# Half A's feed-forward with its row factor on the results, and half B's convolution shared by three engines

## What was changed

**Half A's feed-forward** takes the form of half B's. The operand is the trunk times the gain, written to `Sh[LB]` and `Sl[LB]`, which pw1 no longer needs; ScalarE writes the high part and VectorE the low part as each pw2 result lands. `sum_up` moves behind the first block, the reciprocal into VectorE's first step beside the feed-forward. Line for line the pair becomes half B's: t1 on VectorE, Silu on ScalarE, t3 and the product on VectorE.

**Half B's convolution** is shared as half A's is: of 31 taps VectorE keeps 17 (in PSUM banks 6 and 7, then an add), ScalarE forms 14 products, GpSimd adds them, VectorE joins. A chunk takes six blocks (`BLOCKS_PER_CHUNK`), the eight chunks blocks 0 to 47, and the last join stands at block 50. A chunk's join is the eleventh of the next chunk's VectorE steps. The mean of a chunk stands five blocks behind its last block. The buffers lie in `Sh[LA]` and `Sl[LA]`, which now are free; so the convolution waits for pw2 of half A to end (`x_ok`). GpSimd's new adds stand behind its adds of half A's squares and ahead of its scaling of attention's weights.

The core of the diff, in the order constants, GpSimd, ScalarE, VectorE, TensorE:

```diff
-F0A = Ffn(0, (LA,), (8, 7, 7), PW2A + KC, 5 * KC, 0, 0, 0, True)
+F0A = Ffn(0, (LA,), (8, 7, 7), PW2A + KC, 5 * KC, 0, 0, 0)
+SHARE_B = 14
-CONV_OPS = CW + 1
-STEPS = 5
-MEAN_LAG = 2
+BLOCKS_PER_CHUNK = 6
+CONV_OPS = on_vector(LB, 0) + 2
+JOIN_SLOT = 10
+LAST_JOIN_AT, MEAN_LAG = KC * BLOCKS_PER_CHUNK + 2, 5
...
+            def chunk_sums(hf, n):
+                o, second, products = (cvB[:, n, :], cgB[n % 2][:, :], tapB) if hf else \
+                    (cvA[:, n, :], cg[n % 2][:, :], tap)
+                for i in range(2, shared(hf, n)):
+                    dst = second if i % 2 else o
+                    pool.wait_ge(p_ok, products_before(hf, n) + i + 1)
+                    if i >= 4:
+                        pool.wait_ge(cg_s, sums_before(hf, n) + i - 3)
+                    pool.tensor_tensor(dst, dst, products[:, tap_turn(hf, n, i) % TAP_BUFS, :], ALU.add) \
+                        .then_inc(cg_s, 1)
+                pool.wait_ge(cg_s, sums_before(hf, n) + shared(hf, n) - 2)
+                pool.tensor_tensor(o, o, second, ALU.add).then_inc(cg_ok, 1)
+            for n in range(KC):
+                chunk_sums(LB, n)
...
             for n in range(KC):
                 hi(PW2A + n + 2)
+                act.wait_ge(x_ok, n + 1)
+                act.activation(by_block(Sh[:, LB, n, :]), X(n, LA), ACT.Copy,
+                               scale=col("ffn_norm_g", n)).then_inc(s_hi, 1)
                 squares(SUM_F0A, n, X(n, LA), x_ok, n + 1)
+            hi(F0A.block0 + 2)
             act.activation(spare, eps, ACT.Sqrt)
             root(1, LA, SUM_F0A)
-            for n in range(KC):
-                act.wait_ge(fx_ok, n + 1)
-                act.activation(Sh[:, LA, n, :], tmp[:, n % 4, :], ACT.Copy, scale=col("ffn_norm_g", n)).then_inc(s_hi, 1)
...
             def beside_f0a(i):
+                if i < KC * BLOCKS_PER_CHUNK:
+                    n, part = divmod(i, BLOCKS_PER_CHUNK)
+                    taps(n, SHARE_B * part // BLOCKS_PER_CHUNK, SHARE_B * (part + 1) // BLOCKS_PER_CHUNK, LB)
...
             for n in range(KC):
                 lo(PW2A + n + 2)
                 pw2_out(LA, n)
+                if n:
+                    operand_low(OP_F0A * KC + n - 1, LA, n - 1, col("ffn_norm_g", n - 1), LB)
                 if n >= 2:
                     add_square(SUM_F0A, n - 1)
+            operand_low(OP_F0A * KC + KC - 1, LA, KC - 1, col("ffn_norm_g", KC - 1), LB)
             add_square(SUM_F0A, KC - 1)
-            recip(1, LA)
-            dve.wait_ge(rstd_ok, 2)
-            for n in range(KC + 2):
...
-                        if what == "w1" and not f.scaled:
+                        if what == "w1":
                             dve.wait_ge(mm, f.result0 + r + 1)
                             dve.tensor_tensor(plain, ps[:, bank, :], rstd[:, hf, :], ALU.mult).then_inc(t1_ok, 1)
-                        elif what == "w3" and f.scaled:
-                            dve.wait_ge(mm, f.result0 + r + 1)
-                            dve.wait_ge(silu_ok, h + 1)
-                            dve.tensor_tensor(gated, ps[:, bank, :], plain, ALU.mult).then_inc(g_ok, 1)
...
             def beside_f0a(i):
-                for s in range(STEPS * i, min(STEPS * (i + 1), KC * CONV_OPS)):
-                    conv(LB, *divmod(s, CONV_OPS))
+                if i < KC * BLOCKS_PER_CHUNK:
+                    n, part = divmod(i, BLOCKS_PER_CHUNK)
+                    for s in range(CONV_OPS * part // BLOCKS_PER_CHUNK, CONV_OPS * (part + 1) // BLOCKS_PER_CHUNK):
+                        if s != JOIN_SLOT:
+                            conv(LB, n, s - (s > JOIN_SLOT))
+                        elif n:
+                            join(n - 1, LB)
+                if i == LAST_JOIN_AT:
+                    join(KC - 1, LB)
+                if i == 0:
+                    recip(1, LA)
+                    dve.wait_ge(rstd_ok, 2)
...
-            sum_up(SUM_F0A)
...
             def beside_f0a(i):
+                if i == 0:
+                    sum_up(SUM_F0A)
                 for n in range(KC):
-                    if i == -(-CONV_OPS * (n + 1) // STEPS) + MEAN_LAG:
+                    if i == BLOCKS_PER_CHUNK * (n + 1) + MEAN_LAG:
                         mean(LB, n)
```

More of the change, by code:

```diff
@@ L49 @@
     added0: int
-    scaled: bool
     tail: bool = False
@@ L520, in trunk @@
         tap = at("tap", [P, TAP_BUFS, HT], F32, G_AT + 39 * KB)
+        tapB = at("tapB", [P, TAP_BUFS, HT], F32, S_AT)
+        cgB = [at(f"cgB{r}", [P, HT], F32, S_AT + (6 + 2 * r) * KB) for r in range(2)]
+        partB = [at(f"partB{r}", [P, HT], F32, S_AT + (10 + 2 * r) * KB) for r in range(2)]
         cacc = at("cacc", [P, HT], F32, RSTD_AT + 2 * KB)
@@ L1075, in att_passed @@
                 pool.tensor_tensor(raw[b % 2][:, :, :], raw[b % 2][:, :, :], g, ALU.mult).then_inc(raw_ok, 1)
-            for n in range(KC):
[L1078 to L1086, removed]
+            def chunk_sums(hf, n):
[10 more added lines that the diff above has]
+                pool.tensor_tensor(o, o, second, ALU.add).then_inc(cg_ok, 1)
+            for n in range(KC):
+                chunk_sums(LA, n)
             for m, n in enumerate(SQUARES_G):
@@ L1205, in pad, with taps @@
                 act.activation(upB[:, n, 0:PAD], upA[:, n, HT:UP], ACT.Copy).then_inc(pad_ok, 1)
-            def taps(n, i0, i1):
+            def taps(n, i0, i1, hf=LA):
+                o, second, products, up = (cvB, cgB, tapB, upB) if hf else (cvA, cg, tap, upA)
                 for i in range(i0, i1):
-                    j = CW - SHARE[n] + i
+                    j = on_vector(hf, n) + i
                     wj = dw[:, j * KC + n:j * KC + n + 1]
-                    if i == 0:
+                    if i == 0 and hf:
+                        act.wait_ge(x_ok, KC)
+                        act.wait_ge(pad_ok, n + 1)
+                    elif i == 0:
                         act.wait_ge(u_ok, pair(n, LA) + 1)
@@ L1790, in conv @@
                     dve.wait_ge(pad_ok if hf else zero_ok, n + 1 if hf else 1)
+                    if hf and n == 0:
+                        dve.wait_ge(x_ok, KC)
                     if hf or n:
@@ L1801, in conv, with join @@
                     dve.wait_ge(conv_s, before + i - 1)
-                    last = not hf and i == (w - 1) // 2 * 2
+                    last = i == (w - 1) // 2 * 2
                     if last and n >= 2:
-                        dve.wait_ge(cv_ok, n - 1)
+                        dve.wait_ge(cv_ok, KC * hf + n - 1)
                     dve.scalar_tensor_tensor(part if last else dst, src, wj, dst, ALU.mult, ALU.add).then_inc(conv_s, 1)
[L1807 to L1811, removed]
+            def join(n, hf=LA):
+                o = (cvB if hf else cvA)[:, n, :]
+                dve.wait_ge(conv_s, vector_before(hf, n) + on_vector(hf, n) + 1)
+                dve.wait_ge(cg_ok, KC * hf + n + 1)
+                dve.tensor_tensor(o, o, parts[hf][n % 2], ALU.add).then_inc(cv_ok, 1)
             lo(2)
```

98 lines of the change are left out of this document (39 added, 59 removed).

## The computation

```python
def rmsnorm(x, g):
    y = x * lax.rsqrt(jnp.mean(x * x, axis=-1, keepdims=True) + EPS)
    return y * g

def conformer_conv(h, ...):
    u = h @ pw1_w + pw1_b
    a, gate = jnp.split(u, 2, axis=-1)
    u = a * jax.nn.sigmoid(gate)
    u = depthwise_causal_conv(u, dw_w, width=31) + dw_b
    u = jax.nn.silu(layernorm(u, ln_g, ln_b))
    return u @ pw2_w + pw2_b

def swiglu(h, w1, w3, w2):
    return (jax.nn.silu(h @ w1) * (h @ w3)) @ w2

x = x + conformer_conv(rmsnorm(x, conv_norm_g), ...)
x = x + swiglu(rmsnorm(x, ffn_norm_g[0]), ffn_w1[0], ffn_w3[0], ffn_w2[0])
```

## The kernel as it stood

| what | us |
|---|---|
| median of 3 runs | 2276.29 (2276.28 to 2277.24) |
| the profiled execution | 2277.93 |
| its span, first to last instruction | 2276.1 |
| TensorE busy | 2221.5 (98%) |
| VectorE busy | 1650.2 (72%) |
| ScalarE busy | 962.5 (42%) |
| GpSimd busy | 200.5 (9%) |

### Its profile

One profiled execution on the slowest core, in us unless ns is written; L12 is line 12 of the kernel. 1 busy time (PEld: TensorE's weight loads), 2 busy tenths in 40 slices (PEclk: granted clock), 3 DMA queues, 4 the chain that ended last, 5 costly groups with the idle time before them and its releaser, 6 DMA issues.

```text
span 2276.1 us, 27823 instructions
## 1 busy us (share of the span) xinstructions
PE 2221.5 (98%) x10457; PEld 1811.7 (80%) x10457; DVE 1650.2 (72%) x2556; ACT 962.5 (42%) x1676; POOL 200.5 (9%) x148
## 2 busy tenths in 40 slices
PE   8998899999999999999999999999999999999998
PEld 6876688888888888887777777778788888887887
DVE  7799699899556534445677777774878988887875
ACT  7666432222344422233455555654633232325443
POOL 1885000000000000002111111000000000000000
PEclk9999999999999999999999999999999999999999
DMA  4121233323333333332111111121122333339542
GB/s 154 38 56 47 83 93 101 94 85 101 94 98 96 98 93 98 95 98 66 38 38 38 38 38 38 54 63 52 41 80 88 104 105 102 107 97 323 195 158 107
DMA packets 291826, 204.22 MB, mean 90 GB/s; under 512 B 9109, under 2 KB 258286, under 8 KB 291694
## 3 DMA queue, kind: packets, MB, share of 16 engines
q1 hardware_dynamic: 291694, 202.46, 29.1%
HBM read 176.47 MB, written 25.95 MB: 89 GB/s over the span
## 4 chain that ended last, share of the span: by engine, by line
PE 89%; DVE 6%; ACT 2%; issue 1%; DMA 0%; SPq 0%; POOL 0%; DVEq 0%; ACTq 0%; POOLq 0%
PE ps L2485 28%; PE ps L2487 27%; PE ps L2486 27%; PE ps L2617 3%; PE ps L2466 3%; DVE ps L1805 2%; DVE sc L2083 1%; DVE Wl L1718 0%; ACT sc L1443 0%; PE ps L2538 0%; DVE Sl L1998 0%; DVE rstd L1731 0%; PE ps L2545 0%; DMA raw<-in_pw_w_dram 0%; ACT cvA L1306 0%
## 5 line engine op out<-in xcount | busy, mean ns | idle before, releaser
L2485 PE MATMUL ps<-Sh,Wl 128*128 128x512 f32 x1616 | 656.0, 406 | 16.2 <-DVE Sl L1920 7.1
L2487 PE MATMUL ps<-Sh,Wh 128*128 128x512 f32 x1616 | 632.5, 391 | 0.0
L2486 PE MATMUL ps<-Sl,Wh 128*128 128x512 f32 x1616 | 631.5, 391 | 0.0
L2485 PEld LDWEIGHTS ps<-Sh,Wl 128*128 128x128 f32 x1616 | 305.0, 189 | 95.2 <-issue 26.6
L2487 PEld LDWEIGHTS ps<-Sh,Wh 128*128 128x128 f32 x1616 | 304.4, 188 | 65.8
L2486 PEld LDWEIGHTS ps<-Sl,Wh 128*128 128x128 f32 x1616 | 305.3, 189 | 59.1 <-issue 3.1
L1718 DVE TENSOR_TENSOR Wl<-raw,Wh 128x1024 fp32r<-128x1024 f32 (+1 forms) x182 | 225.1, 1238 | 90.8 <-ACT Wh L1166 89.6
L1166 ACT ACTIVATE Wh<-raw 128x1024 fp32r<-128x1024 f32 (+1 forms) x182 | 187.1, 1032 | 161.8 <-DMA raw<-in_ffn_w_dram 126.0
L1075 POOL TENSOR_TENSOR raw<-raw,vec 128x1024 f32<-128x1024 f32 x24 | 48.0, 2001 | 1092.2 <-DMA raw<-in_w_q_dram 1010.0
L2485 PE MATMUL ps<-G0h,Wl 128*128 128x512 f32 x352 | 138.6, 394 | 0.0
L2487 PE MATMUL ps<-G0h,Wh 128*128 128x512 f32 x352 | 137.0, 389 | 0.0
(11 more groups left out here) (295 smaller groups left out, 4019.4 us busy)
## 6 DMA issues: line engine op xcount, KB each, us to landing
raw<-in_ffn_w_dram SPq DMA_DIRECT2D x130, 512.0 KB, 3.8
raw<-in_pw_w_dram SPq DMA_DIRECT2D x36, 512.0 KB, 3.9
raw<-in_ffn_w_dram SPq DMA_DIRECT2D x32, 448.0 KB, 3.7
draw<-in_ffn_w_dram SPq DMA_DIRECT2D x55, 256.0 KB, 3.9
raw<-in_ffn_w_dram SPq DMA_DIRECT2D x36, 256.0 KB, 4.2
graw<-t_dram SPq DMA_DIRECT2D x36, 256.0 KB, 4.4
graw<-g_dram SPq DMA_DIRECT2D x33, 256.0 KB, 4.4
g_dram<-st SPq DMA_DIRECT2D x27, 256.0 KB, 2.0
```

The costliest lines, as they stand in the source:

```text
L2485: pe.matmul(dst, ll, rh, start=start, stop=False)
L2486: pe.matmul(dst, lh, rl, start=False, stop=False)
L2487: return pe.matmul(dst, lh, rh, start=False, stop=stop)
```

## Expected

The kernel was taken as bound by TensorE, with VectorE running level. From 2276.3 us, -12.5 (start) + 7.8 + 3.3 (groups) + 4.2 (GpSimd) + 5.0 (clock) = +7.8 gave 2284 us, range 2271 to 2293.

## On the chip

New time over old: 1.0025, so close to no change.

| | us |
|---|---|
| changed kernel, median of 8 runs | 2283.39 (2279.31 to 2284.42) |
| kernel before beside it, median of 8 runs | 2276.45 (2273.56 to 2278.69) |
| ratio, 95% interval | 1.0025 (1.0014 to 1.0035) |
| the same two, measured once more | 2282.77 and 2277.82, ratio 1.0023 (1.0014 to 1.0032) |
| profiled execution of the changed kernel, and its span | 2281.07, 2279.3 |

The change makes the kernel slower by a quarter of a per cent, just above the 0.2% that a measurement here can tell; both measurements agree on it. The engines' totals of the page do not say why: TensorE is busy for 98% of the span, as before, VectorE has less to do and ScalarE and GpSimd have more.

The account below looks back on a forecast made before the run.

Parts of the forecast that it names:

- the case that the prediction held likeliest: VectorE's longer pair, GpSimd's adds and slow clock outweigh the start's gain in half A's feed-forward: 2279 to 2289 us, chance 0.50.
- Gain at the start, 12.5: TensorE's gap between pw2 and half A's feed-forward goes, slow clock after it included: 12.5 us gained.
- The pair, 11.9 us: VectorE's w1, w3 pair in half A's feed-forward: 7.68 plus 4.2 of convolution, 11.9 us against TensorE's 11.17.
- half B's bare pair: VectorE's t1 to next t1 at the start of half B's feed-forward, 7.68 us, taken as half A's new pair.
- the 1.65 us: VectorE's idle time per pair, because ScalarE copies the next weights only behind the Silu; said not to be fillable.
- the rival of an absorbed lateness: Weight copy runs ahead of the Silu when VectorE is late, pair 10.3 us, whole gain stands: 2263.8 us, chance 0.14.
- Groups: 7.8 and 3.3: TensorE's loss to VectorE's lateness in half A's feed-forward: 7.8 us in group 0, 3.3 in group 1.
- Clock, 5.0: Lower granted clock behind the gaps at the ends of groups 0 and 1: 2.5 us each, 5 together, bounds 0 and 5.8.
- GpSimd, 4.2: GpSimd's adds block VectorE's two-SBUF-input steps: 0.3 us per pair, over 14 pairs 4.2 us, bounds 0 and 15.
- the meeting at random (15): VectorE's operations meet GpSimd's adds at random: 15 us lost instead of 4.2, 2295 us, chance 0.10.
- four steps of a pair: Steps of VectorE's new pair that GpSimd's adds can hold up: two weight remainders, product and low part.
- The sum, +7.8: All terms together, -12.5 + 7.8 + 3.3 + 4.2 + 5.0: 7.8 us slower, 2284 us, 0.34%.

Follow-up runs that it names:

- experiment 1: Changed kernel with ScalarE's copy of the w3 step's weights made in the w1 step, ahead of the Silu, in half A's feed-forward: 2264.48 us, ratio 0.9945.
- The sharing alone: Changed kernel with half A's operand normed before its feed-forward again and no row factor on results; half B's convolution stays shared, 14 taps: 2277.17 us, ratio 1.0001.
- experiment 2: Changed kernel with GpSimd's sums of half B's convolution made on one column of 512 only, waits and order kept: 2279.27 us, ratio 1.0010.
- experiment 5: Changed kernel with 20 taps shared, the join two blocks earlier than the mean's, and GpSimd's sums on one column of 512: 2264.94 us, ratio 0.9949.

## Afterwards

### Why the prediction was right

The forecast was 2284 us and its mechanism the case that the prediction held likeliest; each term can now be put beside what it measured.

- **Gain at the start, 12.5.** With nothing else lost (experiment 1) the stage takes 685.55 - (273.92 - 5.44) = 417.1 us where before it took 429.5: 12.5, and the medians say 12.8. The sharing alone keeps the old start and the old time.
- **The pair, 11.9 us.** The forecast's pair leaves GpSimd out, so the run to compare is experiment 2, with (359.06 - 276.83) / 7 = 11.75 us over the eight factors of group 0. With GpSimd's full sums it is 11.91, so these add 0.16 a pair where 0.3 was forecast. That half B's bare pair could be carried over with its idle pieces was the step on which all hung. Experiment 1 shows that the 1.65 us come from the order of the queues: with the copy ahead of the Silu the pair is 10.57 with the same work, and the time is 2264.5, where the rival of an absorbed lateness had 2263.8.
- **Groups: 7.8 and 3.3, with 2.5 of slow clock each.** Without GpSimd's part (experiment 2) that is 10.3 and 5.8 against a measured 10.2 and 4.3, and 0.6 behind them where I took none. The gap at the end of group 0 is the 5.4 us forecast. Group 1 was put 1.5 too high. TensorE's timeline in experiment 2 says why: the wait there is 2.45 us, not 3.3, and ten matmuls behind it take 499.29 - 495.31 = 3.98 us for 2.27, so the slow clock costs 1.7, not 2.5.

```profile
495.31 0.50 PE L2496 MATMUL ps<-G0h,Wl 128*128 128x512 f32 x1 [2.45 <-DVE G0l L1938]
...
499.29 0.40 PE L2497 MATMUL ps<-G0l,Wh 128*128 128x512 f32 x1
```

- **Clock, 5.0.** Measured 4.7, at the lower of its levels, 1.2 GHz, behind the waits of 5.40 and 3.75 us. The prediction read that nothing of the lower level shows after a wait of 2.24 us; only the two matmuls of the sum run there before the next wait, so that row says little, and behind the 2.45 us wait of experiment 2 the slow steps do show.
- **GpSimd, 4.2.** Measured 3.3, so the meeting at random (15) is excluded for 14 shared taps. The long remainders that the prediction named are there, the one at 373.34 takes 2.23 us. But it counted four steps of a pair that can be held up and left out the join, which has two inputs in SBUF as well: put at 0.6 us, it takes a mean of 1.22 in the changed kernel between 277 and 500 us and 0.68 in experiment 2. What I had not seen either is how steep this term is: at 20 taps it eats the whole saving. The Trainium skill (SBUF — State Buffer, "Who interferes with whom") says that issue order decides who blocks, that a VectorE instruction with two SBUF inputs contends with a GpSimd one that reads SBUF, and that one with at most one SBUF input does not, outside the two-port modes. The traces agree on both kinds: remainder, product and low part grow by 0.26 to 0.71 us in experiment 5, while the taps stay at 0.75.
- **The sum, +7.8.** 18.5 lost less 12.5 gained is 6.0 in the stage. The forecast was 1.8 too high there, from group 1 and GpSimd. That the median still came within 1 us of 2284 is in part luck: the difference of the medians, forecast as 7.8, was 6.9 in one measurement and 5.0 in the other. (The reciprocal, taken as 3.38 us, is 3.35 in its row; that changes nothing.)

The better version is the changed kernel with the copy ahead of the Silu: 2264.48 us against 2276 to 2278 before, and TensorE has no wait left in half A's feed-forward. What the row factor on the results costs with no sharing at all was not tried; the step from 14 to 8 taps, 19 us, says that it would be slow.

### What to carry to other kernels

When a change puts more steps of a chain across two in-order engines, compare the length of the chain's period, waits included, with the period of the engine that bounds the kernel; a falling busy share says nothing. Then look for what one engine could do before the step that it waits in: here one weight copy moved ahead of a Silu was worth 18 us, while handing six more taps of a chunk to ScalarE and GpSimd was worth almost nothing. And when work is handed to GpSimd, price what it does to VectorE's instructions with two SBUF inputs, at the load that GpSimd will have: the price was 3 us at 14 taps a chunk and took back all of the saving at 20.

### What the runs showed of the hardware

What GpSimd's sums cost VectorE grew faster than their number. Between 277 and 500 us the product takes a mean of 0.69 us with the sums on one column and, with full sums, 0.69 with 8 taps shared, 0.76 with 14 and 1.40 with 20 taps and the early join. The order counts beside the number: with 14 taps and the copy ahead of the Silu it is 0.86. One meeting of the run with 20 taps and the early join, VectorE's timeline and then GpSimd's: the remainder starts 0.41 us after a GpSimd sum and takes 2.28 us instead of 1.22, and the sum takes 1.61.

```profile
346.79 2.28 DVE L1733 TENSOR_TENSOR Wl<-raw,Wh 128x1024 fp32r<-128x1024 f32 x1
```

```profile
346.38 1.61 POOL L1099 TENSOR_TENSOR cvB<-cvB,cgB 128x512 f32<-128x512 f32 x1
```

The two runs with 20 taps differ only in the place of the join, and the product's mean is 1.06 us in the one and 1.40 in the other; why was not settled.
